# Ten weight casts move from GpSimd to ScalarE at the heads of the two layers

### What does this kernel compute?

```python
def second_block(x, c, w_ada, b_ada, g_pre, g_post, w_in, ...):
    for l in range(DEPTH_2):                       # 2 layers
        mod = c_act @ w_ada[l] + b_ada[l]
        shift, scale, gate = [m[:, None, :] for m in split_cols(mod, (D, D, D))]
        h = rms_norm_2(x, g_pre[l]) * (1.0 + scale) + shift
        (cq, ckv, kr, za, qb_, kb_, vb_, zb, qc, kc, vc, zc, gcols) = split_cols(h @ w_in[l], IN_SPLITS)
        o_a = (mla_branch(...) * jax.nn.silu(za)) @ w_o_mla[l]
        o_b = (swa_branch(...) * jax.nn.silu(zb)) @ w_o_swa[l]
        o_c = (diff_branch(...) * jax.nn.silu(zc)) @ w_o_diff[l]
        g = jax.nn.sigmoid(gcols).reshape(B, S, N_BRANCH, D)
        y = (g[:, :, 0] * o_a + g[:, :, 1] * o_b + g[:, :, 2] * o_c) @ w_out[l]
        x = x + gate * rms_norm_2(y, g_post[l])
    return x
```

### What was edited?

ScalarE now casts the high parts of pieces 2 to 7 of the first layer (after `ln_copies(0, 0)`) and of the four pieces of the second layer's third section, a gate block of 512 columns (before `ln_squares(1, 1)`). GpSimd skips those pieces. The waits ahead of a cast are in one function for both engines, and VectorE waits for the semaphore of the engine that casts the piece. The semaphore `conv_hi` is renamed `act_hi`, and `conv_high` is renamed `act_high`; hunks that only rename are left out.

```diff
--- before.py
+++ after.py
@@ -505,6 +505,32 @@
             return [v[slot[n]][:, 0:nk * w].rearrange("p (k n) -> p k n", k=nk)[:, :, i * w // m:(i + 1) * w // m]
                     for v in (ring, ring_r)] + [homes[hi_home[h][0]][:, 0:nk * w // m].rearrange("p (k n) -> p k n", k=nk)]
 
+        layer_parts = [[h for h, part in enumerate(parts_of) if plan[part[0]][:2] == ("w_in_2", l)] for l in range(L2)]
+        ACT_HIGH = list(range(2, 8)) + [q for h in layer_parts[1][4:6] for q in (2 * h, 2 * h + 1)]
+
+        def high_ready(q):
+
+            if q in ACT_HIGH:
+                return act_hi.sem, TT + 4 * len(CONV_SPLIT) + ACT_HIGH.index(q) + 1
+            return hi_done.sem, sum(i not in ACT_HIGH for i in range(q + 1))
+
+        def weight_high(eng, q):
+
+            n = parts_of[q // 2][0]
+            if q % 2 == 0 or q == ACT_HIGH[0]:
+                eng.wait_ge(landed[slot[n]], arrived(n))
+                home, before = hi_home[q // 2]
+                if before is not None:
+                    eng.wait_ge(hi_read, before + 1)
+                elif home == "q0":
+                    eng.wait_ge(*block_free(max(m for m in range(n2) if slot[m] == RING - 1)))
+                if plan[n][0] == "w_out_2" and home == "q0" or home == "p":
+                    eng.wait_ge(un_V.sem, 8 * (3 * plan[n][1] + (3 if home == "q0" else 0)))
+                if home == "g":
+                    eng.wait_ge(bo_dve.sem, 12 * plan[n][1])
+            raw_, _, hi = piece(q)
+            return raw_, hi
+
         def piece(q):
 
             return [v[:, q % 2 * v.shape[1] // 2:(q % 2 + 1) * v.shape[1] // 2] for v in part_views(q // 2)]
@@ -2175,6 +2201,12 @@
                                  scale=s_col[:, l, k:k + 1], bias=modc[:, l * MODS + k:l * MODS + k + 1])
                     last.then_inc(ln_act.sem, ln_act.one(f"n{2 * t + i}"))
 
+            def weight_highs(pieces):
+
+                for q in pieces:
+                    raw_, hi = weight_high(act, q)
+                    f(hi, raw_, ACT.Copy).then_inc(act_hi.sem, act_hi.one("part"))
+
             def latent_squares(t):
                 act.wait_ge(pj_act.sem, pj_act.n)
                 for i, (lo, n) in enumerate(((0, RQ), (RQ, RKV))):
@@ -2190,6 +2222,8 @@
             combine_root(0)
             combine_square("x", 1, 1).then_inc(cmb_act.sem, cmb_act.one("mean1"))
             ln_copies(0, 0)
+            act.wait_ge(sw_pe.sem, 2)
+            weight_highs(ACT_HIGH[:6])
             combine_root(1)
             f(small[:, 4:6], small[:, 16:18], ACT.Sqrt).then_inc(cmb_act.sem, cmb_act.one("root"))
             warm(ACT.Silu)
@@ -2333,6 +2367,8 @@
                     f(stat3[:, 12 + t:13 + t], stat3[:, c + 1:c + 2], ACT.Sqrt, scale=1.0 / D, bias=stat3[:, c:c + 1]
                       ).then_inc(w2_act.sem, w2_act.one(f"rms{t}"))
                     if l < L2 - 1:
+                        if t:
+                            weight_highs(ACT_HIGH[6:])
                         ln_squares(l + 1, t)
                         ln_copies(l + 1, t)
 
@@ -2350,7 +2386,7 @@
 
                 for q in range(lo_done.n, min(2 * h + 2, 2 * len(parts_of), lo_done.n + most)):
                     raw_, lo, hi = piece(q)
-                    dve.wait_ge(hi_done.sem, q + 1)
+                    dve.wait_ge(*high_ready(q))
                     tt(lo, raw_, hi.bitcast(F32), ALU.subtract).then_inc(lo_done.sem, lo_done.one("piece"))
 
             def split(x, hi, lo, done, step):
@@ -3197,20 +3233,9 @@
 
             pool.wait_ge(sw_pe.sem, 2)
             for q in range(2 * len(parts_of)):
-                n = parts_of[q // 2][0]
-                raw_, _, hi = piece(q)
-                if q % 2 == 0:
-                    pool.wait_ge(landed[slot[n]], arrived(n))
-                    home, before = hi_home[q // 2]
-                    if before is not None:
-                        pool.wait_ge(hi_read, before + 1)
-                    elif home == "q0":
-                        pool.wait_ge(*block_free(max(m for m in range(n2) if slot[m] == RING - 1)))
-                    if plan[n][0] == "w_out_2" and home == "q0" or home == "p":
-                        pool.wait_ge(un_V.sem, 8 * (3 * plan[n][1] + (3 if home == "q0" else 0)))
-                    if home == "g":
-                        pool.wait_ge(bo_dve.sem, 12 * plan[n][1])
-                nc.gpsimd.tensor_copy(hi, raw_).then_inc(hi_done.sem, hi_done.one("piece"))
+                if q not in ACT_HIGH:
+                    raw_, hi = weight_high(pool, q)
+                    nc.gpsimd.tensor_copy(hi, raw_).then_inc(hi_done.sem, hi_done.one("piece"))
 
 
 # ---- launch: one core; inputs and outputs as the reference has them ----
```

More of the change, by code:

```diff
@@ L515, in hybrid_kernel @@
         front_dve = Steps(sem("front_dve"), "one margins xn0 cols0 xn1 n2 n3 n6 n7 cols scalT sz g gc halves rows masks done")
-        conv_hi, conv_lo = Steps(sem("conv_hi"), "part"), Steps(sem("conv_lo"), "part")
+        act_hi, conv_lo = Steps(sem("act_hi"), "part"), Steps(sem("conv_lo"), "part")
         conv_pe = Steps(sem("conv_pe"), "pair")
@@ L1843, in inverse_norms, with act_high @@
                     f(nsq[i], nsq[i], ACT.Exp, scale=-0.5).then_inc(norm_act.sem, 1)
-            def conv_high(s):
+            def act_high(s):
                 act.wait_ge(landed[slot[CONV_SPLIT[s]]], arrived(CONV_SPLIT[s]))
@@ L1851, in conv_high @@
                     raw_, _, hi = conv_piece(s, p)
-                    f(hi, raw_, ACT.Copy).then_inc(conv_hi.sem, conv_hi.one("part"))
+                    f(hi, raw_, ACT.Copy).then_inc(act_hi.sem, act_hi.one("part"))
             act.wait_ge(front_dve.sem, front_dve.at("n7"))
@@ L1857, in _ @@
                 act.wait_ge(front_act.sem, front_act.at("n5"))
-                f(xs_hi[:, k], xT[:, k], ACT.Copy).then_inc(conv_hi.sem, conv_hi.one("part"))
-            conv_high(0)
+                f(xs_hi[:, k], xT[:, k], ACT.Copy).then_inc(act_hi.sem, act_hi.one("part"))
+            act_high(0)
             act.wait_ge(front_dve.sem, front_dve.at("cols"))
@@ L1875, in _ @@
                     if n == 4 * (CONV_SPLIT[s] - 1) - 1:
-                        conv_high(s)
+                        act_high(s)
                 if n >= 3:
@@ L2443, in conv_low @@
                     raw_, lo, hi = conv_piece(s, i)
-                    dve.wait_ge(conv_hi.sem, conv_part(s, i))
+                    dve.wait_ge(act_hi.sem, conv_part(s, i))
                     tt(lo, raw_, hi.bitcast(F32), ALU.subtract).then_inc(conv_lo.sem, conv_lo.one("part"))
@@ L2450, in _ @@
                 k = slice(t * DK // 2, (t + 1) * DK // 2)
-                dve.wait_ge(conv_hi.sem, t + 1)
+                dve.wait_ge(act_hi.sem, t + 1)
                 tt(xs_lo[:, k], xT[:, k], xs_hi[:, k].bitcast(F32), ALU.subtract).then_inc(conv_lo.sem, conv_lo.one("part"))
```

### What did one profiled run look like?

How to read it: one execution, slowest core, us unless ns; L and a number is a source line. 1 busy time by engine, 2 the same in 40 slices (tenths; PEclk the granted TensorE clock), 3 DMA queues, 4 the chain that set the end, 5 groups by cost and what they waited for, 6 DMA issues and landing times.

```text
span 1225.7 us, 16034 instructions
## 1 busy us (share of the span) xinstructions
PE 1081.5 (88%) x6379; PEld 796.2 (65%) x6379; DVE 671.7 (55%) x1175; ACT 419.7 (34%) x1003; POOL 225.2 (18%) x207
## 2 busy tenths in 40 slices
PE   7999999989896755667799999999898999999987
PEld 6999754557673211222387987977677798788666
DVE  4986966435844100010554556768784346666875
ACT  4767442237543100000355213115234521321432
POOL 0000011411201000000320231332541123223250
PEclk9999999999997987688899999999999999999999
DMA  8542346798179999999954253453332426344310
GB/s 247 204 155 87 138 136 208 281 376 311 53 307 339 423 421 422 420 421 418 339 150 172 93 193 131 138 206 103 121 133 86 172 70 210 138 138 166 109 69 35
DMA packets 96539, 255.57 MB, mean 209 GB/s; under 512 B 10193, under 2 KB 16642, under 8 KB 84690
## 3 DMA queue, kind: packets, MB, share of 16 engines
q1 hardware_dynamic: 92604, 250.82, 55.8%
q0 software_dynamic: 1152, 3.06, 1.1%
q10 hardware_dynamic: 2710, 0.68, 0.3%
HBM read 251.70 MB, written 2.59 MB: 207 GB/s over the span
## 4 chain that ended last, share of the span: by engine, by line
PE 53%; DMA 18%; DVE 17%; ACT 7%; issue 2%; SPq 2%; POOL 1%; DVEq 0%; ACTq 0%; POOLq 0%
PE bank L834 50%; DMA ring<-in_w_gate_dram 6%; DMA bias<-in_w_up_dram 4%; DVE ring_r L2354 4%; PE bank L843 3%; DVE acc L2478 3%; DMA ring<-in_w_up_dram 2%; DMA ring<-in_w_ada_dram 2%; ACT L1785 1%; DMA ring<-in_w_down_dram 1%; DMA ring<-in_w_in_dram 1%; ACT ring L1785 1%; DMA ring<-in_w_out_dram 1%; DVE ring L2491 1%; SPq L756 1%
## 5 line engine op out<-in xcount | busy, mean ns | idle before, releaser
L3213 POOL CAST w_hi_r<-ring 128x1024 fp32r<-128x1024 f32 x136 | 152.4, 1149 | 618.4 <-DMA ring<-in_w_in_dram 255.3
L2354 DVE TENSOR_TENSOR ring_r<-ring,w_hi_r 128x1024 fp32r<-128x1024 f32 x136 | 185.8, 1396 | 51.9 <-POOL w_hi_r L3213 51.9
L834 PE MATMUL bank<-ring_r,xT_hi 128*128 128x512 f32 (+2 forms) x448 | 172.2, 384 | 0.0
L834 PE MATMUL bank<-w_hi_r,xT_hi 128*128 128x512 f32 (+1 forms) x368 | 148.1, 402 | 7.8 <-DVE xT_r L2359 3.3
L834 PE MATMUL bank<-w_hi_r,xT_r 128*128 128x512 f32 (+1 forms) x368 | 141.9, 386 | 0.0
L834 PE MATMUL bank<-ring,xsT 128*32 128x512 f32 x320 | 76.7, 785 | 23.3 <-DMA ring<-in_w_gate_dram 8.0
L2478 DVE SCALAR_TENSOR_TENSOR acc<-raw,cols,acc 128x256 f32<-128x256 f32 x216 | 86.8, 481 | 16.4 <-ACT acc L1785 16.3
L834 PEld LDWEIGHTS bank<-ring_r,xT_hi 128*128 128x128 f32 x448 | 85.2, 190 | 14.5
L834 PEld LDWEIGHTS bank<-w_hi_r,xT_hi 128*128 128x128 f32 x368 | 69.6, 189 | 33.2 <-issue 9.3
L834 PE MATMUL bank<-xT,ring 128*128 128x256 f32 x384 | 84.5, 380 | 0.0
L834 PEld LDWEIGHTS bank<-xT,ring 128*128 128x128 f32 x384 | 72.7, 190 | 10.3 <-issue 0.6
(11 more groups left out here) (424 smaller groups left out, 2162.7 us busy)
## 6 DMA issues: line engine op xcount, KB each, us to landing
ring<-in_w_in_dram SPq DMA_DIRECT2D x34, 2048.0 KB, 7.9
ring<-in_w_ada_dram SPq DMA_DIRECT2D x24, 1024.0 KB, 7.3
ring<-in_w_gate_dram SPq DMA_DIRECT2D x24, 1024.0 KB, 21.4
ring<-in_w_out_dram SPq DMA_DIRECT2D x8, 2048.0 KB, 8.4
ring<-in_w_up_dram SPq DMA_DIRECT2D x16, 1024.0 KB, 26.2
ring<-in_w_down_dram SPq DMA_DIRECT2D x16, 1024.0 KB, 25.9
ring<-in_w_in_dram SPq DMA_DIRECT2D x12, 1024.0 KB, 8.7
bias<-in_w_up_dram SPq DMA_DIRECT2D x6, 1024.0 KB, 24.9
```

What stands on the lines that cost most here:

```text
L834: return release(nc.tensor.matmul(o, lhsT, rhs, start=start, stop=stop))
L2354: tt(lo, raw_, hi.bitcast(F32), ALU.subtract).then_inc(lo_done.sem, lo_done.one("piece"))
L3213: nc.gpsimd.tensor_copy(hi, raw_).then_inc(hi_done.sem, hi_done.one("piece"))
```

### How long did it take before?

| what | value |
|---|---|
| time, median of 3 runs | 1224.91 us (1223.39 to 1225.8) |
| the profiled execution's own time | 1227.59 us |
| its span | 1225.7 us |
| PE busy | 1081.5 us (88%) |
| DVE busy | 671.7 us (55%) |
| ACT busy | 419.7 us (34%) |
| POOL busy | 225.2 us (18%) |
| POOL CAST w_hi_r<-ring, L3213, x136 | 152.4 us |
| DVE TENSOR_TENSOR ring_r<-ring,w_hi_r, L2354, x136 | 185.8 us, 51.9 us idle before it for POOL |
| chain that ended last | PE 53%, DMA 18%, DVE 17%, ACT 7%, POOL 1% |

### What did the forecast say?

TensorE was taken to bound the layers, waiting at each head for VectorE's chain. Gains of 1.5 + 2.3 = 3.8 us at best, less 0.5 set aside, gave 1221.6 us, range 1218.2 to 1225.0.

### What happened to the run time?

Faster: a run takes 0.54% less time than it did.

| | kernel before | changed kernel |
|---|---|---|
| time, median (7 runs each) | 1224.91 us (1223.29 to 1227.25) | 1219.61 us (1217.31 to 1221.83) |
| ratio, 95% interval | | 0.9946 [0.9932, 0.9959] |
| profiled execution: its time / span | 1227.59 / 1225.7 us | 1221.83 / 1220.0 us |

What follows compares the result with a forecast made beforehand.

Steps and rivals of the forecast that it cites:

- The main cause: Both layer heads: GpSimd's casts and VectorE's low-part subtractions stretch each other, a 1024-wide subtraction taking 1.89 us beside a cast.
- the head of each layer hangs on VectorE: Head of each layer: TensorE waits for the chain of the second 128 tokens, which runs through VectorE.
- The 0.5 us set aside: Whole kernel: 0.5 us left off the summed gain for buffers and other waits that end last afterwards.
- The first head, forecast at 1.5 us: First layer: six casts move from GpSimd to ScalarE, and the second tokens gain about 1.5 us.
- The 2.4 us that four operations of VectorE should give back: First layer: without GpSimd's casts after 604.08, VectorE regains 0.5 to 0.7 us on each of four operations.
- That cap: First layer: ScalarE, busy with six casts of some 5.8 us to 611.2, limits the gain to about 1.5 us.
- TensorE's wait of 1.30 us: First layer: VectorE forms pieces 2 and 3 before TensorE asks, so its 1.30 us wait goes.
- The second head, forecast at 2.3 us: Second layer: four casts leave GpSimd, four subtractions fall from 6.35 to about 4.0 us, work behind them 2.3 us earlier.
- the best case: Both heads together: 1.5 + 2.3 = 3.8 us gained at best.
- The way to a slower kernel: ScalarE's casts take twice its copy's time or hold its queue; first layer's second tokens 4 us late, 1229 us; slower 0.09.

### Why was the prediction right, and where its sum was too small?

**The main cause.** The change takes GpSimd's casts away from beside VectorE's work, and VectorE's instructions, which the second 128 tokens of each layer wait for, go back to their own length. In the second layer four 832-wide subtractions went from 6.35 to 3.82 us, and in the first a 1024-wide one from 1.89 to 1.22 us, with the three shorter operations around it 2.44 us in all. The number that shows it is from a kernel in which ScalarE made all ten high parts as in the changed one, but GpSimd made ten casts of the same sizes that nobody used: 1226.44 us, 1.0005 times the kernel before [0.9993, 1.0016], with the 1.89 us back. The casts on ScalarE bring nothing by themselves; what pays is that GpSimd no longer makes them. In the other direction, with all casts left on GpSimd and four only held until the subtractions were done, these took 3.82 us as well.

The Trainium skill has the rule in SBUF — State Buffer, "Who interferes with whom": a VectorE instruction with two SBUF inputs contends with a GpSimd instruction that reads SBUF, and ScalarE's ports are its own. The traces agree on both: the subtractions stretch beside GpSimd and took 0.97 us each beside ScalarE's copies, and the product with one operand in PSUM took 1.28 us beside GpSimd as without it. Its "the other fully blocks" is nearly what was seen: four subtractions (3.82 us alone) and four casts (about 1.0 us each alone) took 7.25 us from the first start at 915.27 to the last end at 922.52, where strict turns would make some 7.8.

**That the head of each layer hangs on VectorE, and that both gains reach the end.** Right. With the first head changed alone the kernel was 2.0 us faster (ratio 0.9984), with the second alone 2.8 us (0.9977), and in the profile of the changed kernel the lead of 5.76 us reached behind the second head stays to the last instruction. The 0.5 us set aside for buffers and later waits was not lost: from the first head to the end, the changed kernel's second profile is 4.9 us shorter than the kernel before with the same number of half-clock stretches, and the two heads in it make 5.0. TensorE is busy in 229 of the 235 us between 625 and 860 us, and passes a lead on.

**The first head, forecast at 1.5 us.** Mechanism right, this term of the sum too small: it measured 2.05 us in the first pair of profiles and 2.0 to 2.5 us over all. The 2.4 us that four operations of VectorE should give back were right: 2.44 us. What cut them to 1.5 us in the forecast was ScalarE, thought busy with its six casts until 611.2 us; these took 5.2 us instead of 5.8 and ended at 611.03. That cap cost nothing that the profiles show: the next square began at 610.89 us, 0.14 us ahead of the recorded end of the last cast, as one ScalarE operation follows another there, and also 0.03 us after VectorE finished the product that it squares, the same 0.03 us as in the kernel before, where ScalarE stood idle. Both were ready at once, in all three profiles with these casts on ScalarE and nothing in their place on GpSimd, so VectorE alone would have allowed no earlier start. That the two coincide is luck. The 2.44 us shrank to 2.05 because GpSimd's first two casts, which the change leaves alone, began 0.6 us earlier against VectorE in this execution and stretched two small operations of VectorE for the norm (0.84 and 0.95 us) where it had been one (0.16 and 1.00 us). In the second profile of the changed kernel they fell as in the kernel before, and the head is 2.47 us shorter. TensorE's wait of 1.30 us went, as forecast.

**The second head, forecast at 2.3 us.** Measured 2.53 us: the four subtractions fell to 3.82 us and not to 4.0. ScalarE's casts, from 912.47 to 916.37, were over 2.6 us before it was needed, as forecast.

**What the sum left out.** 3.8 us was called the best case, 3.3 us forecast, and 5.3 us measured between the medians (6.6 by the ratio). The two heads make 4.6 us in the first pair of profiles and 5.0 in the second profile of the changed kernel; the 3.8 us counted 1.5 us for the first head, which is worth 2.0 to 2.5, and the 0.5 us set aside was not needed. In the first pair of profiles another 1.34 us came from TensorE's clock: the kernel before ran eight or so matmuls at half clock (1.2 and not 2.4 GHz) from 876.6 us on, after a wait of 2.27 us, and the changed kernel did not after one of 2.26 us. That is not the change's doing as such, because a second profile of the changed kernel has such a stretch at 872.5 us and another near 1180 us. So it has to be subtracted before 5.76 us is read as the worth of the edit. Whether both heads together make such stretches rarer on average is open: by the ratios over all executions 2.0 and 2.8 us alone make 4.8, both together measured 6.6 [5.0, 8.3] and, in a second comparison, 7.1 [5.1, 8.9] us. The intervals of the parts are each over 1 us wide to either side, so the difference of about 2 us can be chance, and no run here decides it. It does not come from the two heads: with the clock alike they and all behind them make 4.9 us. Ahead of them the executions differ by more than that difference: the same product of VectorE before the first head, which the change does not touch, starts between 594.61 and 598.37 us in the seven profiles.

**The way to a slower kernel** (ScalarE's casts at twice the time of its copies, or a late piece holding its queue, 1229 us) did not come: two 1024-wide casts to fp32r took 2.04 us on ScalarE, two of its 1024-wide copies 2.18 us, and no cast held it up beyond the forecast.

### What carries over to other kernels?

Before asking whether an engine waits, look at how long its own instructions take with and without a neighbour: the wait for GpSimd (51.9 us) was the same in both kernels, and the gain lay in instructions that took 1.5 to 2.6 times what they take alone. A test for it is cheap: put the suspected neighbour back as work that nobody uses. When work moves off GpSimd, place it in a hole of ScalarE that ends before its next step on the critical chain, and beside work of VectorE that GpSimd would have stretched; only held back on GpSimd, it stretched the next instruction with two SBUF inputs instead (1.41 to 2.52 us).

### What did the runs show of the hardware?

VectorE's casts suffer too: with GpSimd casting beside it, a 128x512 cast of one SBUF operand took 1.09 us where it takes 0.43 us alone, more in proportion than a subtraction of two operands of the same size (1.24 us against 0.69). These are recorded durations; how much of them is waiting inside the instruction the profile doesn't part.

TensorE's half-clock stretches come and go between executions of one program. Around 872 to 880 us six of seven profiles have one; the one without is the changed kernel's first, and its second has it. Near 922 to 930 us, behind the second head, they differ as well. The run with the first head alone, TensorE's timeline:

```profile
924.10 1.97 PE L869 MATMUL bank<-eye,y 128*128 128x128 f32 x8 [4.73 <-DVE y L2928]
```

The changed kernel's second profile, TensorE's timeline:

```profile
922.14 1.09 PE L869 MATMUL bank<-eye,y 128*128 128x128 f32 x8 [2.21 <-DVE y L2928]
```

The eight transposes take 1.97 us at 1.2 GHz after an idle time of 4.73 us, and 1.09 us at 2.4 GHz after one of 2.21 us. But the run with idle casts (3.90 us idle) took 1.09 us too, and only then fell, so the length of the wait alone doesn't say when. In such a stretch a matmul of 512 columns took 0.43 us from start to start, against 0.23 us at full clock, and where one profile has such a stretch and another has none, it set the instructions behind it back by 1.2 to 1.4 us, over half of what one head gives: two single profiles can't be compared to better than that without reading the clock. The Trainium skill says in TensorE: Matmul & The Clock Gate, "What's actually happening", that the same kernel shows other numbers of slow matmuls at its start from run to run; the changed kernel's two profiles differ in the same way in the middle of the kernel, with one and two such stretches behind 625 us.
